# RWKV-7 chunk chain on one Trainium2 core: the next pair's projections at one place a chunk, and a chunk's output products one chunk later

## The chip, the core and the metric

One NeuronCore of a Trainium2 chip runs the whole program. Times are microseconds (us) of device time for one execution; lower is better. The engines run their own queues and meet at semaphores: TensorE (PE in the profile, its weight loads PEld), VectorE (DVE), ScalarE (ACT), GpSimd (POOL) and SyncE (SP), the latter two used here to issue DMAs. TensorE's clock is granted at one of two levels, 2.4 GHz (shown as 1.00) or 1.2 GHz (0.50).

## The reference

One layer of a hybrid decoder for 1024 prompt tokens and 8 sample tokens of width 1024. The part around the change is the RWKV-7 recurrence, 16 heads of 64, float32:

```python
def step(S, inp):                      # per token, per head; S is value x key
    r_t, w_t, k_t, v_t, kk_t, a_t = inp
    sa = jnp.einsum('bhvk,bhk->bhv', S, -kk_t)
    S = (S * w_t[:, :, None, :]
         + sa[..., None] * (kk_t * a_t)[:, :, None, :]
         + v_t[..., None] * k_t[:, :, None, :])
    o_t = jnp.einsum('bhvk,bhk->bhv', S, r_t)
    return S, o_t
...
proj = xn @ lp['w_in']                 # r, k, v, decay and rate inputs, gates
shifted = token_shift(proj[..., :N_SHIFT], prev @ lp['w_in'][:, :N_SHIFT], lp['mu'])
a = jax.nn.sigmoid((lp['a0'] + a_lo @ lp['a2']).astype(f32))
kk = kk / jnp.maximum(jnp.sqrt(jnp.sum(kk * kk, axis=-1, keepdims=True)), 1e-12)
```

Around it stand a gated linear attention (GLA) in four heads, the output projection and a SwiGLU feed-forward.

## The kernel before

Two heads (one of 64 rows each in the 128 partitions) make a pair; there are NP = 8 pairs. The 1024 tokens of a pair are cut into NC = 16 chunks of CR = 64 tokens. Within a chunk the recurrence is rewritten as small matmuls of 64x64 per head (HALVES are the two partition halves), and only the state is carried on from chunk to chunk.

Work on a pair has two phases. The first makes the pair's inputs: 81 projection matmuls (PRODUCTS, in order W, A, K, R, N, V over three blocks of tokens; W, A and N need one matmul a block, K, R and V eight), with side work on the other engines. The second (chunk_products, second_phase) transposes keys and values, builds the Gram matrices of every chunk and inverts them by doubling. Then the chain of 16 chunks runs. The loop is pipelined: in pass i, TensorE runs the chain of pair i-1 with the first phase of pair i laid between, then the second phase of pair i. The loop runs i = 1 to 7; ahead of it stands pair 0's own first and second phase, and behind it the chain of pair 7 with nothing laid between.

A chunk of the chain is three steps on TensorE, each followed by a short step on VectorE that TensorE's next one waits for:

- stage 0: AK x VTT + AR x S into bank 3 (gated by s_ready); VectorE copies it to RH (L1345).
- stage 1: Y x RH into bank 4 (gated by rhs_ready); VectorE copies it to U (L1348).
- stage 2: KTT x VTT + BTT x U into bank 5 (gated by u_ready), then the chunk's outputs, six matmuls into bank 6 or 7; VectorE makes the new state from bank 5, the decay DC and SD (L1352). SD is the old state scaled by ScalarE.

What lies between the steps is set by a table by hand. There are SLOTS = 48 slots, one a stage, and slot(m) spreads the first SPREAD = 75 products evenly over the first 47; the last six stand between the transposes. The side work has no order of its own: first_phase(i, s) on ScalarE and VectorE is called once a slot, after that slot's chunk_side, and each operation is done where s is the slot in which its product ended plus a fixed number. On ScalarE these are the tanh of W and A, the mixes of K, R and V with their neighbours (mix, which frees nothing yet), squares_of_k, inverse_length (table load, Ln, table load, Exp over all tokens) and the decays; on VectorE shift_block (which frees the bank of a mixed block), bound_k (which frees the bank of an N block, L1310), log_decay and rate, scale_k, kk (two products over 1032 columns, L1314 and L1316) and decayed_keys (L1320, L1321). A product with kt == 0 first waits (gate) until its bank is freed. Every engine works strictly in the order of its queue, so an operation that waits holds all that stand behind it.

## Time and profile before

| | us |
|---|---|
| median of 3 runs (3003.09 to 3005.94) | 3003.91 |
| profiled execution, its own time | 3008.99 |
| its span, first to last instruction | 3007.1 |
| TensorE busy | 2740.2 (91%) |
| VectorE busy | 886.5 (29%) |
| ScalarE busy | 589.7 (20%) |

The page has TensorE's busy share in 40 slices of 75 us. The GLA heads stand in the first nine, pair 0's first phase from about 666 us, the loop's seven passes from 786 to 1918, the last chain to 1970, and the output and feed-forward products behind. A pass of the loop can be told by its first copy L1345, at 951.5 for the second and 1114.6 for the third. The pass whose rows are shown is the second, from 950.7 on. The groups of lines on the page name nearly all matmuls L501, the line of the helper mm, so the stretches are read from timelines and windows, by time.

### The profile page before, as it was taken

How to read it: one execution, taken by the hardware profiler on the slowest of the kernel's cores; microseconds unless marked ns; L12 is line 12 of the kernel's file. 1: busy time of each engine (PE TensorE's matmuls, PEld its weight loads, DVE VectorE, ACT ScalarE, POOL GpSimd, SP SyncE). 2: the span in 40 equal slices, each digit the busy share in tenths (PEclk: the TensorE clock that was granted, in tenths of full speed). 3: DMA queues.
4: the chain of work that ended last, by engine and by line, in shares of the span. 5: the costliest groups of instructions: out<-in, count | busy, mean ns of one | idle time of the engine just before them, and what ended most of it. 6: DMA issues, size and time to landing. Idle time of an engine off the chain costs nothing.

```text
span 3007.1 us, 53897 instructions
## 1 busy us (share of the span) xinstructions
PE 2740.2 (91%) x23205; PEld 2051.7 (68%) x23205; DVE 886.5 (29%) x1624; ACT 589.7 (20%) x921; POOL 19.1 (1%) x26
## 2 busy tenths in 40 slices
PE   5979797979999999999999999828699999999997
PEld 3657575756666666757575756618699999986665
DVE  1121202024344353535253534472311111100001
ACT  2211212122130212121121212021322222200001
POOL 0000000000000000000000000010000000000000
PEclk8989897979898989999898989759899999999999
DMA  3010101010000000000000000012011111110111
GB/s 131 15 58 14 61 11 72 0 45 1 30 2 31 2 31 2 32 1 10 23 3 30 3 31 2 30 43 105 7 49 42 49 46 44 49 72 20 38 38 56
DMA packets 19272, 99.94 MB, mean 33 GB/s; under 512 B 4688, under 2 KB 4880, under 8 KB 15264
## 3 DMA queue, kind: packets, MB, share of 16 engines
q1 hardware_dynamic: 17472, 88.05, 8.1%
q0 software_dynamic: 1632, 9.21, 0.8%
q8 instruction: 159, 2.61, 0.4%
q14 instruction: 9, 0.07, 0.0%
HBM read 85.91 MB, written 11.34 MB: 32 GB/s over the span
## 4 chain that ended last, share of the span: by engine, by line
PE 89%; DVE 6%; issue 3%; ACT 2%; DMA 1%; SPq 0%; DVEq 0%; ACTq 0%
PE bank L501 89%; ACT arena L872 1%; DMA arena<-in_consts 0%; DVE arena L1262 0%; DVE arena L1264 0%; DVE arena L1416 0%; DVE arena L1175 0%; DVE arena L1552 0%; ACT L872 0%; DVE arena L1249 0%; DMA arena<-in_w_pair 0%; DVE merged_low L1482 0%; DVE arena L1571 0%; DVE x_low L1556 0%; DVE arena L1239 0%
## 5 line engine op out<-in xcount | busy, mean ns | idle before, releaser
L501 PE MATMUL bank<-arena 64*64 64x64 f32 (+9 forms) x19426 | 2143.0, 292 | 222.0 <-DVE arena L1510 58.0
L501 PEld LDWEIGHTS bank<-arena 64*64 64x64 f32 (+2 forms) x19426 | 1454.9, 155 | 908.2 <-issue 504.0
L501 PE MATMUL bank<-merged_high,gate_up_high 128*128 128x344 f32 x1056 | 338.6, 321 | 23.6 <-DVE gate_up_low L1541 23.6
L501 PE MATMUL bank<-x_low,gate_up_high 128*128 128x344 f32 x1056 | 338.0, 320 | 0.0
L501 PE MATMUL bank<-merged_high,gate_up_low 128*128 128x344 f32 x1056 | 337.9, 320 | 0.0
L872 ACT ACTIVATE arena<-arena 128x64 f32<-128x64 f32 (+7 forms) x289 | 178.2, 634 | 721.9 <-DVE arena L1567 309.5
L501 PEld LDWEIGHTS bank<-merged_high,gate_up_high 128*128 128x128 f32 x1056 | 199.0, 188 | 24.1 <-issue 24.1
L501 PEld LDWEIGHTS bank<-merged_high,gate_up_low 128*128 128x128 f32 x1056 | 199.1, 189 | 0.0
L501 PEld LDWEIGHTS bank<-x_low,gate_up_high 128*128 128x128 f32 x1056 | 198.9, 188 | 0.0
L872 ACT ACTIVATE arena<-bank,arena 128x348 f32<-128x348 f32 (+3 forms) x180 | 97.2, 548 | 350.9 <-PE bank L501 344.2
L872 ACT ACTIVATE arena<-bank 128x344 f32 (+4 forms) x114 | 51.4, 457 | 509.0 <-PE bank L501 309.1
L1541 DVE TENSOR_TENSOR gate_up_low<-arena,gate_up_high 128x1024 fp32r<-128x1024 f32 x44 | 53.8, 1225 | 307.7 <-ACT gate_up_high L1109 307.7
L872 ACT ACT_TABLE_LOAD x77 | 98.8, 1283 | 36.6 <-DVE arena L1310 19.1
L1567 DVE TENSOR_TENSOR arena<-bank,arena 128x344 f32 x24 | 12.4, 517 | 293.0 <-PE bank L501 293.0
L1109 ACT CAST gate_up_high<-arena 128x1024 fp32r<-128x1024 f32 x44 | 46.1, 1048 | 258.2 <-DMA arena<-in_w_gu 258.2
L1345 DVE COPY arena<-bank 128x64 f32<-128x64 f32 x128 | 28.7, 224 | 204.3 <-PE bank L501 204.1
L1352 DVE SCALAR_TENSOR_TENSOR arena<-bank,arena 128x64 f32<-128x64 f32 x128 | 36.3, 284 | 134.6 <-PE bank L501 134.1
L1423 DVE TENSOR_TENSOR arena<-bank,arena 128x512 f32<-128x512 f32 x80 | 55.3, 691 | 59.7 <-PE bank L501 58.8
L1439 DVE TENSOR_TENSOR arena<-arena,bank 128x512 f32<-128x512 f32 x64 | 43.9, 686 | 78.5 <-PE bank L501 78.5
L1348 DVE COPY arena<-bank 128x64 f32<-128x64 f32 x128 | 28.8, 225 | 129.5 <-PE bank L501 129.2
L501 PE MATMUL bank<-merged_high,wo_high 128*128 128x344 f32 x192 | 62.4, 325 | 4.6 <-DVE wo_low L1526 4.6
L1547 DVE TENSOR_TENSOR arena<-bank,arena 128x344 f32 (+1 forms) x66 | 33.9, 514 | 109.1 <-PE bank L501 109.1
(131 smaller groups left out, 1020.2 us busy)
## 6 DMA issues: line engine op xcount, KB each, us to landing
arena<-in_w_gu SPq DMA_DIRECT2D x44, 512.0 KB, 3.6
arena<-in_w_pair SPq DMA_DIRECT2D x8, 2112.0 KB, 8.1
arena<-in_w_gla SPq DMA_DIRECT2D x4, 3072.0 KB, 9.5
arena<-in_w_d SPq DMA_DIRECT2D x7, 1408.0 KB, 6.0
arena<-in_xT SPq DMA_DIRECT2D x16, 516.0 KB, 6.6
out_yT<-arena SPq DMA_DIRECT2D x8, 516.0 KB, 3.1
arena<-in_gla_s POOLq DMA_DIRECT2D x4, 1024.0 KB, 5.1
out_glas<-arena POOLq DMA_DIRECT2D x4, 1024.0 KB, 4.1
```

Of the source, the lines that this page charges most:

```text
L501: return nc.tensor.matmul(out, lhsT, rhs, start=start, stop=stop)
L872: return nc.scalar.activation(out, in_, func, bias=bias, scale=scale)
L1109: nc.scalar.copy(WGHR[q][:, :], WGL[q].rearrange("p k n -> p (k n)")).then_inc(gu_hi, 1)
L1345: V_.tensor_copy(RH, bank[3][:, 0:HD]).then_inc(rhs_ready, 1)
L1348: V_.tensor_copy(U, bank[4][:, 0:HD]).then_inc(u_ready, 1)
L1352: V_.scalar_tensor_tensor(SS[(c + 1) % 2], bank[5][:, 0:HD], DC[:, c:c + 1], SD, ALU.mult, ALU.add).then_inc(s_ready, 1)
L1423: V_.tensor_tensor(PP[:, cs, :], lx, over(CON[:, C_OFF + 64 * lv:C_OFF + 64 * lv + 64], 8), ALU.mult).then_inc(inv_c, 1)
L1439: V_.tensor_tensor(X_[:, cs, :], X_[:, cs, :], bank[5 + hf][:, :].rearrange("p (c t) -> p c t", t=CR), ALU.subtract).then_inc(inv_xr, 1)
L1541: V_.tensor_tensor(WGLR[q][:, :], WGL[q].rearrange("p k n -> p (k n)"), WGHR[q][:, :].bitcast(F32), ALU.subtract).then_inc(gu_lo, 1)
L1547: V_.tensor_tensor(ACTV[:, ft, c0:c0 + n], bank[b][:, 0:n], ACTV[:, ft, c0:c0 + n], ALU.mult).then_inc(out_of[b], 1)
L1567: V_.tensor_tensor(H[:, m, c0:c0 + n], bank[b][:, 0:n], H[:, m, c0:c0 + n], ALU.add).then_inc(out_of[b], 1)
```

## The change

- TensorE: the 48 slots are replaced by a table of 16 numbers, QUOTA, how many products stand behind each chunk (6, then mostly 5, with 3 in chunk 11 for the N products). All of a chunk's three steps come first, then its products.
- A chunk's six output matmuls (chunk_out) are taken out of the third step and stand in the next chunk, between its first and its second step; the last chunk's stand at its end.
- AK x VTT of the next chunk (own_keys) and KTT x VTT of this one need no result of the chain; they stand between the second step and the wait for U.
- ScalarE and VectorE: chunk_side handles a whole chunk, first_phase is called once a chunk, behind it, and the fixed numbers are in chunks now. The mixes are done in the chunk in which the product ends, not a slot later. The copy of the first eight chunks' outputs moves to chunk 8, the other behind chunk 15.

The core of the diff:

```diff
-        SLOTS = 3 * NC
-        SPREAD = len(PRODUCTS) - 6
+        QUOTA = [6, 5, 5, 5, 5, 5, 5, 5, 5, 4, 4, 3, 5, 5, 4, 4]
+        SPREAD = sum(QUOTA)
+        FIRST = [sum(QUOTA[:c]) for c in range(NC + 1)]
         def slot(m):
-            return m * (SLOTS - 1) // SPREAD if m < SPREAD else SLOTS
+            return next((c for c in range(NC) if m < FIRST[c + 1]), NC)
...
+            def own_keys(i, c):
+                for r in HALVES:
+                    mm(bank[3][r, 0:HD], AK[r, c, 0, :], VTT[r, c, :], True, False)
+            def chunk_out(i, c):
+                ob = bank[6 + c // 8]
+                cols = slice((c % 8) * CR, (c % 8 + 1) * CR)
+                for r in HALVES:
+                    mm(ob[r, cols], VTT[r, c, :], AK[r, c, 1, :], True, False)
+                    mm(ob[r, cols], SS[c % 2][r, :], AR[r, c, 1, :], False, False)
+                    last = mm(ob[r, cols], U[r, :], GT[r, c, :], False, True)
+                last.then_inc(o_done, 1)
+            def chunk_step(i, c):
+                if c == 0:
+                    own_keys(i, 0)
+                gate(s_ready, i * (NC + 1) + (c + 1))
+                for r in HALVES:
+                    last = mm(bank[3][r, 0:HD], AR[r, c, 0, :], SS[c % 2][r, :], False, True)
+                last.then_inc(rhs_done, 1)
+                if c:
+                    chunk_out(i, c - 1)
+                else:
+                    gate(inv_yr, i * 11 + 11)
+                gate(rhs_ready, i * NC + (c + 1))
+                for r in HALVES:
+                    last = mm(bank[4][r, 0:HD], Y[r, c, :], RH[r, :], True, True)
+                last.then_inc(u_done, 1)
+                for r in HALVES:
+                    mm(bank[5][r, 0:HD], KTT[r, c, :], VTT[r, c, :], True, False)
+                if c + 1 < NC:
+                    own_keys(i, c + 1)
+                gate(u_ready, i * NC + (c + 1))
+                for r in HALVES:
+                    last = mm(bank[5][r, 0:HD], BTT[r, c, :], U[r, :], False, True)
+                last.then_inc(s_done, 1)
+                if c + 1 == NC:
+                    chunk_out(i, c)
...
-                for s in range(SLOTS):
-                    chunk_step(i - 1, s // 3, s % 3)
-                    for m in range(SPREAD):
-                        if slot(m) == s:
-                            projection(i, m)
+                for c in range(NC):
+                    chunk_step(i - 1, c)
+                    for m in range(FIRST[c], FIRST[c + 1]):
+                        projection(i, m)
...
-                        if s == ends[job, b] + 1:
+                        if s == ends[job, b]:
                             mix(job, b, mu)
...
-                if s == ends["N", 2] + 7:
+                if s == ends["N", 2] + 3:
                     inverse_decays()
...
-                if s == ends["N", 2] + 5:
+                if s == ends["N", 2] + 3:
                     kk()
-                if s == ends["N", 2] + 9:
+                if s == ends["N", 2] + 4:
                     decayed_keys()
```

The order on TensorE, before, around chunk 12 of the loop. 64x64 are the chain's matmuls, 128x344 the N products, 128x348 those of V block 0; a name in brackets is the semaphore waited for.

```order
L501 MATMUL bank<-arena 64x64 [waits rhs_ready]
L501 MATMUL bank<-arena 64x64
L501 MATMUL bank<-arena 128x344 [waits bank1_evacuated]
L501 MATMUL bank<-arena 64x64 [waits u_ready]
L501 MATMUL bank<-arena 64x64 x9
L501 MATMUL bank<-arena 128x344 [waits bank2_evacuated]
L505 REGISTER_ALU
L501 MATMUL bank<-arena 128x348 [waits bank0_evacuated]
L505 REGISTER_ALU
L501 MATMUL bank<-arena 64x64 [waits state_ready]
L501 MATMUL bank<-arena 64x64 x3
```

The same place after:

```order
L503 MATMUL bank<-arena 128x344 [waits bank2_evacuated]
L507 REGISTER_ALU
L503 MATMUL bank<-arena 64x64 [waits state_ready]
L503 MATMUL bank<-arena 64x64 x7
L507 REGISTER_ALU
L503 MATMUL bank<-arena 64x64 [waits rhs_ready]
L503 MATMUL bank<-arena 64x64 x5
L503 MATMUL bank<-arena 64x64 [waits u_ready]
L503 MATMUL bank<-arena 64x64
L507 REGISTER_ALU
L503 MATMUL bank<-arena 128x348 [waits bank0_evacuated]
L503 MATMUL bank<-arena 128x348 x4
```

Between any two waits of the chain stood one or two projections; now all three waits of a chunk follow each other with small matmuls alone, and the projections stand in a row behind.

ScalarE, before, from the inverse length on. 128x64 is the scaling of the state, 128x348 from a bank the mix of V block 0, 128x1024 the inverse decays.

```order
L872 ACT_TABLE_LOAD [waits bank2_evacuated,bank1_evacuated]
L872 ACTIVATE arena<-arena 128x1032 [waits bank0_evacuated]
L872 ACT_TABLE_LOAD
L872 ACTIVATE arena<-arena 128x1032 [waits k_square_logs_ready]
L1008 REGISTER_ALU
L872 ACTIVATE arena<-arena 128x64 [waits state_ready]
L961 REGISTER_ALU
L872 ACTIVATE arena<-bank,arena 128x348 [waits bank2_evacuated,bank0_done]
```

After:

```order
L885 ACTIVATE arena<-bank,arena 128x348 [waits bank2_evacuated,bank0_done]
L986 REGISTER_ALU
L885 ACT_TABLE_LOAD [waits bank2_evacuated,bank1_evacuated]
L885 ACTIVATE arena<-arena 128x1032 [waits bank0_evacuated]
L885 ACT_TABLE_LOAD
L885 ACTIVATE arena<-arena 128x1032 [waits k_square_logs_ready]
L1019 REGISTER_ALU
L885 ACTIVATE arena<-arena 128x64 [waits state_ready]
```

The mix of V block 0 stood behind the inverse length and stands ahead of it now.

VectorE, before, around the two products of kk (L1314, L1316):

```order
L1345 COPY arena<-bank 128x64 [waits rhs_done]
L1348 COPY arena<-bank 128x64 [waits u_done]
L1314 SCALAR_TENSOR_TENSOR arena<-arena 128x1032 [waits k_inverse_length_ready]
L1316 TENSOR_TENSOR arena<-arena 128x1032 [waits kk_ready]
L1150 REGISTER_ALU
L1352 SCALAR_TENSOR_TENSOR arena<-bank,arena 128x64 [waits state_scaled,state_update_done,vector_step]
```

After:

```order
L1368 SCALAR_TENSOR_TENSOR arena<-bank,arena 128x64 [waits state_scaled,state_update_done]
L1313 REGISTER_ALU
L1315 SCALAR_TENSOR_TENSOR arena<-bank,arena 128x348 [waits mu_ready]
L1334 SCALAR_TENSOR_TENSOR arena<-arena 128x1032 [waits k_inverse_length_ready]
L1336 TENSOR_TENSOR arena<-arena 128x1032 [waits kk_ready]
L1170 REGISTER_ALU
L1362 REGISTER_ALU [waits vector_step]
L1363 COPY arena<-bank 128x64 [waits rhs_done]
```

They stood ahead of a state update; they stand between a state update and the next chunk's first copy now, with V block 0 ahead of them.

## Rows read from the trace of the kernel before

**Rows 1.** The page: TensorE's clock in 40 slices; chain by engine
```profile
PEclk8989897979898989999898989759899999999999
...
PE 89%; DVE 6%; issue 3%; ACT 2%; DMA 1%; SPq 0%; DVEq 0%; ACTq 0%
```

**Rows 2.** Windows, TensorE: stretch, us, busy (passes), granted clock, DMA share, GB/s
```profile
950.70:969.20 18.50, 18.46 (x93) 0.50 0.01 2
969.30:1036.10 66.80, 66.80 (x573) 1.00 0.00 1
...
675.00:700.00 25.00, 25.00 (x86) 0.99 0.00 0
```

**Rows 3.** Timeline, first TensorE row of a loop pass: start, us, idle before
```profile
950.74 9.63 PE L501 MATMUL bank<-arena 64*64 64x64 f32 x51 [5.40 <-issue]
```

**Rows 4.** Timeline, TensorE's weight loads in one chunk, full clock
```profile
1011.27 1.19 PEld L501 LDWEIGHTS bank<-arena 64*64 64x64 f32 x22 [0.48 <-issue]
1012.94 1.26 PEld L501 LDWEIGHTS bank<-arena 64*64 64x64 f32 x12 [0.48 <-issue]
1014.69 0.56 PEld L501 LDWEIGHTS bank<-arena 64*64 64x64 f32 x6 [0.48 <-issue]
1015.72 0.20 PEld L501 LDWEIGHTS bank<-arena 64*64 64x64 f32 x4 [0.48 <-issue]
```

**Rows 5.** Timeline, VectorE's copy of U in the same chunk
```profile
1015.07 0.23 DVE L1348 COPY arena<-bank 128x64 f32<-128x64 f32 x1 [1.38 <-PE bank L501]
```

**Rows 6.** Timeline, one chunk of the last pair
```profile
1950.35 0.48 PE L501 MATMUL bank<-arena 64*64 64x64 f32 x4 [0.41 <-DVE arena L1345]
1950.87 0.22 DVE L1348 COPY arena<-bank 128x64 f32<-128x64 f32 x1 [0.66 <-PE bank L501]
...
1951.24 2.00 PE L501 MATMUL bank<-arena 64*64 64x64 f32 x28 [0.41 <-DVE arena L1348]
1951.98 0.28 DVE L1352 SCALAR_TENSOR_TENSOR arena<-bank,arena 128x64 f32<-128x64 f32 x1 [0.88 <-PE bank L501]
```

**Rows 7.** Timeline, ScalarE: start of the inverse length; its Exp with a state scaling
```profile
1019.24 1.28 ACT L872 ACT_TABLE_LOAD   x1 [2.33 <-DVE arena L1310]
...
1022.91 1.30 ACT L872 ACTIVATE arena<-arena 128x1032 f32<-128x1032 f32 x2
```

**Rows 8.** Timeline, VectorE: an N block; the two kk products and what follows
```profile
1018.63 0.51 DVE L1310 TENSOR_SCALAR arena<-bank 128x344 f32<-128x344 f32 x1
...
1024.72 1.28 DVE L1314 SCALAR_TENSOR_TENSOR arena<-arena 128x1032 f32<-128x1032 f32 x1
1026.04 1.23 DVE L1316 TENSOR_TENSOR arena<-arena 128x1032 f32<-128x1032 f32 x1
1027.31 0.28 DVE L1352 SCALAR_TENSOR_TENSOR arena<-bank,arena 128x64 f32<-128x64 f32 x1
1027.51 0.57 DVE L1295 SCALAR_TENSOR_TENSOR arena<-bank,arena 128x348 f32<-128x348 f32 x1
```

**Rows 9.** Timeline, pair 0: TensorE's two waits and ScalarE's mix of V block 0
```profile
703.34 11.31 PE L501 MATMUL bank<-arena 128*128 128x344 f32 x38 [0.72 <-DVE arena L1298]
715.17 8.47 PE L501 MATMUL bank<-arena 64*64 64x64 f32 x140 [0.51 <-DVE arena L1321]
...
709.45 0.53 ACT L872 ACTIVATE arena<-bank,arena 128x348 f32<-128x348 f32 x1
```

**Rows 10.** Timeline and windows, TensorE, before the GLA heads: a wait and the clock behind
```profile
82.76 1.97 PE L501 MATMUL bank<-arena 16*128 16x348 f32 x6 [2.70 <-DVE arena L1203]
...
85.00:88.00 3.00, 3.00 (x6) 0.54 0.81 325
88.00:91.00 3.00, 3.00 (x10) 0.90 0.00 0
```

**Rows 11.** Windows, all engines, last pair: stretch, busy by engine, granted clock
```profile
1950.00:1960.00 10.00, 7.43 (x96) 6.47 (x96) 2.32 (x10) 1.04 (x3) 0.00 (x0) 0.50 0.01 2
```

More of the change, by code:

```diff
@@ L782, in _ @@
             with pe.Fori(1, NP) as i:
-                for s in range(SLOTS):
-                    chunk_step(i - 1, s // 3, s % 3)
-                    for m in range(SPREAD):
-                        if slot(m) == s:
-                            projection(i, m)
+                for c in range(NC):
+                    chunk_step(i - 1, c)
+                    for m in range(FIRST[c], FIRST[c + 1]):
+                        projection(i, m)
                 chunk_products(i, True)
-            for s in range(SLOTS):
-                chunk_step(NP - 1, s // 3, s % 3)
+            for c in range(NC):
+                chunk_step(NP - 1, c)
             for g in range(3):
@@ L1000, in first_phase, with chunk_scale, out_copy @@
                     inverse_length()
-                if s == ends["N", 2] + 7:
+                if s == ends["N", 2] + 3:
                     inverse_decays()
-            def chunk_side(i, s):
-                c = s // 3
-                if s % 3 == 0:
-                    act.wait_ge(s_ready, i * (NC + 1) + (c + 1))
-                    f(SD, SS[c % 2], ACT.Copy, scale=DC[:, c:c + 1]).then_inc(s_scaled, 1)
-                if s % 3 == 2 and c % 8 == 7:
-                    act.wait_ge(o_done, i * NC + (c + 1))
-                    nc.scalar.copy(O[:, (c - 7) * CR:(c + 1) * CR], bank[6 + c // 8][:, :]).then_inc(o_ready, 1)
+            def chunk_scale(i, c):
+                act.wait_ge(s_ready, i * (NC + 1) + (c + 1))
+                f(SD, SS[c % 2], ACT.Copy, scale=DC[:, c:c + 1]).then_inc(s_scaled, 1)
+            def out_copy(i, hf):
+                act.wait_ge(o_done, i * NC + (8 * hf + 8))
+                nc.scalar.copy(O[:, 8 * hf * CR:(8 * hf + 8) * CR], bank[6 + hf][:, :]).then_inc(o_ready, 1)
             def norm_square(i, job):
@@ L1035, in second_phase @@
                         if m == 2:
-                            first_phase(i, SLOTS + 1)
+                            first_phase(i, NC)
                 if previous:
@@ L1047, in _, with chunks @@
             act.wait_ge(p_start, 1)
-            for s in range(SLOTS):
+            for s in range(NC):
                 first_phase(0, s)
             second_phase(0, False)
+            def chunks(i, following):
+                for c in range(NC):
+                    chunk_scale(i, c)
+                    if c == 8:
+                        out_copy(i, 0)
+                    if following is not None:
+                        first_phase(following, c)
+                out_copy(i, 1)
             with act.Fori(1, NP) as i:
                 act.wait_ge(p_start, i + 1)
-                for s in range(SLOTS):
-                    chunk_side(i - 1, s)
-                    first_phase(i, s)
+                chunks(i - 1, i)
                 second_phase(i, True)
-            for s in range(SLOTS):
-                chunk_side(NP - 1, s)
+            chunks(NP - 1, None)
             act.wait_ge(sv_done, 1)
@@ L1324, in first_phase @@
                     for dst, job, rest in ((K, "K", P_CMUK), (R, "R", P_CMUR), (V, "V", P_CMUV)):
-                        if s == ends[job, b] + 1:
+                        if s == ends[job, b] + 1 or (s == NC + 1 and ends[job, b] == NC - 1):
                             shift_block(dst, job, b, rest)
@@ L1328, in first_phase @@
                         bound_k(b)
-                if s == ends["W", 2] + 2:
+                if s == ends["W", 2] + 1:
                     log_decay()
-                if s == ends["A", 2] + 4:
+                if s == ends["A", 2] + 2:
                     rate()
@@ L1459, in _ @@
             begin(0)
-            for s in range(SLOTS):
+            for s in range(NC):
                 first_phase(0, s, step)
@@ L1465, in _ @@
                 begin(i)
-                for s in range(SLOTS):
-                    chunk_side(i - 1, s)
-                    first_phase(i, s, st)
+                for c in range(NC):
+                    chunk_side(i - 1, c)
+                    first_phase(i, c, st)
                 second_phase(i, True, st)
                 end(NP - 1)
-            for s in range(SLOTS):
-                chunk_side(NP - 1, s)
+            for c in range(NC):
+                chunk_side(NP - 1, c)
             centre(NP - 1, J_WO - 1, step)
```

59 lines of the change are left out of this document (14 added, 45 removed).

## Prediction

> **What bounds the kernel now.** I read the page first. TensorE ends the chain of waits for 89% of the span, and its granted clock dips once in every pair of heads [rows 1]. So what counts is the time of TensorE's own queue, idle or at half rate, in seven loop passes, the first pair and the last pair. The windows of one loop pass come next [rows 2]: for 18.5 us after the loop's start the granted clock is 0.50 (1.2 GHz), for the next 66.8 us 1.00 (2.4 GHz), with TensorE busy throughout. What comes before the low stretch is 5.40 us in which TensorE idles at the loop's branch [rows 3]. The change leaves that. In the chunk phase (85.4 us of a pass, 950.7 to 1036.1) TensorE never waits for VectorE: every copy hides under projections. Only the last pair, which has none, shows the bare waits [rows 6], at a clock of 0.50 [rows 11].
>
> **Prices.** Each float32 matmul is two passes in the trace. A projection pass costs 25.00 / 86 = 0.29 us at full clock [rows 2]. The weight loads of one chunk at full clock start its three steps [rows 4]: 1.67 us for 20 small passes and 2 projection passes, 1.75 for 8 and 4, 1.04 for 4 and 2. Less 0.29 a projection pass this leaves 1.09, 0.59 and 0.46 us for 20, 8 and 4 small passes, that is some 0.04 a pass and 0.30 for the turn to projections and back. The whole chunk with 4 projections takes 4.45 us.
>
> A bare wait: in the last pair (clock 0.50) the U product starts at 1950.35, VectorE copies at 1950.87, the next product starts at 1951.24 [rows 6], so 0.89. At full clock the U product starts at 1014.69 and its copy at 1015.07, 0.38 later [rows 4, 5], and then 0.37 as above: 0.75 us.
>
> **Two turns fewer, two waits more.** New chunk at full clock: state product to U product 0.75 (the 16 passes with the postponed outputs need 0.30 less than the 20, about 0.63, so they fill that wait nearly), U product to state update 0.75 (8 passes, about 0.35, fill half of it), state update, turn and n projections to the next chunk 1.04 + 0.58 (n - 1). With n = 4 that is 4.28 against 4.45: **-0.17 us a chunk, -2.7 a pass**. Two turns give 0.60 back and the two waits, chiefly the second, take 0.4. The third wait (state update) is covered by 4 or 5 projections. Bounds: no wait shows at all, -0.6 a chunk; waits of the last pair's length (0.89), +0.1. I take the full-clock rows, since 13 of 16 chunks run there.
>
> **The same queue, later on other engines.** ScalarE and VectorE now do a chunk's side work after all three of the chunk's waits. Three places no longer fit.
>
> Chunk 12. Its first product (V, block 0) waits until the bank of the N product is bounded (L1310, 0.51 us [rows 8]), which VectorE now does only after the state update of chunk 12, 0.28 us long. The product could start some 0.15 after the update matmuls and starts 1.15 after: **+1.0 a pass** (0.5 to 1.2).
>
> Chunk 14. ScalarE must first mix V block 0, which is the third product of chunk 13, and only then runs load, Ln, load, Exp and the state scaling, 1019.24 to 1024.21, 4.97 us [rows 7]. Counted from the first update matmul of chunk 13: the sixth projection pass starts at 1.8 (1.04 + 4 x 0.29, less 0.4, my estimate of the way from the last projection pass to the next small one) and is done half a us later, the mix runs 2.3 to 2.85 (0.53 [rows 9]), state scaling of chunk 14 done at 7.8. Chunk 14's update is complete at 5.2 (3.36 for five products, two waits of 0.75, 0.38), so the new state comes at 8.15, while chunk 15's first product is due at 4.86 + 2.78 = 7.64 and starts at 8.3: **+0.65** (0 to 1.5).
>
> Chunk 15. Behind that state update VectorE has V block 0 (0.57, of which some 0.1 overlaps) and the two 1032-wide products, 1024.72 to 1027.31, 2.59 us [rows 8], and only then chunk 15's first copy: free at 11.1, wanted at 8.3 + 0.38 = 8.7: **+2.4** (0.5 to 3). Before, the same two products also delayed a state update (1027.31), but projections lay under it.
>
> **The clock.** In that last wait TensorE has only the 12 output passes: idle about 2.3 us and thinly used for 5. A wait of 2.70 us followed by little work took the clock from 1.00 to 0.54 [rows 10]. So I expect a fall at the end of the chunk phase in nearly every pass, over 3 to 7 us, under products that fill the queue at half rate: **+2.2** (0 to 6). At the loop's start the other way: five products stand in an unbroken row in chunk 1, and after the fall in [rows 10] unbroken products had the clock at 0.90 within 6 us, while broken ones need the 18.5 us of [rows 2]. I take 3 us less at half clock, **-1.3** (-5 to 0).
>
> The Trainium skill, in "TensorE: Matmul & The Clock Gate" under HAM oscillation, shows the fall for waits of 3 to 5 us between groups of matmuls. By that a wait of 2.3 us would cause none and the +2.2 would go; the 2.70 us of [rows 10] speak against it, and the trace decides.
>
> Per pass: -2.7 + 1.0 + 0.65 + 2.4 + 2.2 - 1.3 = +2.25, over seven passes +15.8.
>
> **First pair** (no chain, but the same side work by chunk). The mix of V block 0 ran right behind the Exp, at 709.45 [rows 9]; now the 4.7 us of inverse length follow the mix instead. The keys come about 3.5 us later: 4.7, less the wait of 0.72 at 703.34, which goes, and 0.5 of V block 0, which VectorE now has done by then. TensorE already waited 0.51 for them at 715.17 [rows 9]: now some 4.5 in all, +3.4, and a clock fall as above, +3: **+6.4** (3 to 12).
>
> **Last pair**, at clock 0.50. Before, a chunk is TensorE's 0.48 + 0.41 + 2.00 + 0.41 = 3.30 us [rows 6]. After: 1.0 for the 16 passes (0.06 each by the 28 in 2.00 us less the tail), 0.89, and update to state to next product 0.94 (0.74 to the state update at 1951.98, taken from its first of 8 passes; with only 4 passes ahead 0.52, then 0.28 and 0.14): 2.85 to 2.9. **-6** over 15 chunks (-4 to -8). Before, the outputs lay under the state update; now they lie under the first copy, and the key products under the second.
>
> Nothing changes in the DMAs: SyncE's and GpSimd's waits are the same and neither is on the chain.
>
> Sum: +15.8 + 6.4 - 6 = **+16 us**. On the profiled execution (3008.99, span 3007.1) that gives 3025; the median of the runs shown is 3003.91, 5.1 lower, so **3020 us**.
>
> **Rivals.** (a) The clock does not fall at the ends of the chunk phases: -15.4 for seven passes, giving 3005, within 0.2% of before. For it: the wait is shorter than in any row that shows a fall. (b) Faster: the clock returns inside chunk 0, whose six W and A products now also stand in one row, so that half rate lasts 8 us instead of 15. That is worth a further 3.5 us a pass, -24: 2996, and 2980 together with (a). It decides from some 6 us less of half rate per pass than I assume. Against it: W and A use 64 of 128 rows each, and such products stand in the stretch of [rows 2] that stays at 0.50. (c) The fall lasts through the transposes and the inverse, where matmuls are small as in the last pair, which runs at 0.50 [rows 11]: 5 us more a pass, 3055. Against it: in that phase TensorE is busy without gaps and merge-gate products lie between. (d) The move does nothing but reorder (waits as long as the turns saved): that is (a).
>
> **How the numbers follow.** Forecast 0.44, (a) 0.16, (b) 0.23, (c) 0.17. The range 2990 to 3046 takes in the forecast with its bounds, all of (a), most of (b) and the near end of (c). A measurement of this kernel can tell 0.2% (6 us): faster 0.23, same 0.16, slower 0.61.
>
> **What would show it.** In the trace after: weight loads of 64x64 starting once a chunk after projections; TensorE idle before the U product about 0.1 us and before the update about 0.3, 112 times each; a chunk of four products in 4.3 us and five in 4.9. Waits of TensorE of some 1 us on L1330 (chunk 12), 0.6 on the state and over 2 us on the first copy of chunk 15, seven times, behind ACT's state scaling. Clock 0.50 just before the transposes, and for some 15 us instead of 18.5 at the loop's start. Passes of some 164 to 165 us instead of 162; last pair 43 instead of 49 us. It is wrong if ScalarE has the inverse length done before chunk 14's update, or if the clock follows other rules than the two waits I read it from.

## The result, and the profile after

| | before | after |
|---|---|---|
| median of the runs, us | 3003.50 (3000.11 to 3005.94, 4 runs) | 3042.42 (3040.32 to 3045.89, 4 runs) |
| ratio, 95% interval | | 1.0129 [1.0114, 1.0144] |
| profiled execution, us (span) | 3008.99 (3007.1) | 3041.79 (3040.2) |

The change costs 39 us, 1.3%. The forecast was slower, at 3020: the sign and the range held, the size did not.

The page of the changed kernel, its slices of the granted clock and its chain by engine, answers to [rows 1]:

```profile
PEclk9989797979998999989898989958899999999999
...
PE 85%; DVE 7%; issue 4%; ACT 3%; DMA 1%; DVEq 0%; SPq 0%; ACTq 0%
```

TensorE fell from 89% to 85% of the chain; VectorE, ScalarE and issue rose by a point each, as rounded. Here are TensorE's rows of one loop pass (timeline; the second pass, as in the rows of before): start, us, tiles and passes, and in brackets the idle before and who ended it.

```profile
961.34 0.78 PE L503 MATMUL bank<-arena 64*64 64x64 f32 x8 [5.40 <-issue]
962.53 5.10 PE L503 MATMUL bank<-arena 64*64 64x64 f32 x24 [0.41 <-DVE arena L1363]
968.84 1.49 PE L503 MATMUL bank<-arena 64*128 64x346 f32 x2 [1.21 <-ACT arena L885]
971.50 8.67 PE L503 MATMUL bank<-arena 64*128 64x338 f32 x46 [1.16 <-ACT arena L885]
...
991.11 4.68 PE L503 MATMUL bank<-arena 64*64 64x64 f32 x42 [0.18 <-DVE arena L1365]
...
1029.06 4.41 PE L503 MATMUL bank<-arena 128*128 128x348 f32 x38 [0.89 <-DVE arena L1330]
...
1042.04 0.82 PE L503 MATMUL bank<-arena 64*64 64x64 f32 x16 [0.67 <-DVE arena L1368]
1045.34 0.45 PE L503 MATMUL bank<-arena 64*64 64x64 f32 x8 [2.48 <-DVE arena L1363]
1046.08 6.05 PE L503 MATMUL bank<-arena 64*64 64x64 f32 x56 [0.29 <-DVE arena L1365]
```

The 5.40 us at the branch are those of [rows 3]. A middle chunk (991.11), against the three steps of [rows 4], shows one wait of 0.18 us, before the state update, and none before the U product. The waits in chunks 12 (1029.06), 14 (1042.04) and 15 (1045.34) are the three that the prediction named. The two of 1.2 us for ScalarE in chunk 0 it did not name, and before they are not there.

The windows of TensorE over this pass and one stretch of a later one (stretch, us, busy and passes, granted clock, DMA share, GB/s) answer to [rows 2]:

```profile
961.20:978.20 17.00, 14.07 (x73) 0.50 0.01 2
978.40:1046.50 68.10, 61.35 (x577) 1.00 0.00 1
1046.60:1049.90 3.30, 3.30 (x14) 0.50 0.05 15
1050.00:1060.00 10.00, 9.51 (x145) 1.00 0.01 2
...
1125.40:1145.60 20.20, 14.40 (x74) 0.50 0.01 2
```

The clock is at 0.50 for 17 us behind the first matmul of this pass and of the five that follow; there it falls some 3 us earlier, while TensorE still idles at the branch, so that the whole stretch is over 20 us. In the first pass it lasts 10 us. The clock falls a second time behind the wait of 2.48 us, for 3.4 us. That second fall comes in all seven passes. In [rows 2] TensorE was busy throughout its stretch at 0.50; here it idles 3 of 17 us.

The starts of VectorE's first copies (L1345 before, L1363 after) cut a pass into its chunks. I read them from the timelines of both kernels; "to the transposes" is from the last of them to ScalarE's first copy of a transposed block (L1033 before, L1046 after).

| us | before | after |
|---|---|---|
| first copy of the first loop pass | 786.54 | 795.84 |
| chunks 0 to 2, mean of 7 passes | 22.22 | 22.99 |
| chunks 3 to 11 | 44.22 | 41.58 |
| chunk 12 / 13 / 14 | 5.06 / 5.05 / 5.25 | 5.81 / 4.87 / 7.57 |
| chunk 15 to the transposes | 3.41 | 7.22 |
| chunk phase, mean of 7 | 85.22 | 90.04 |
| second phase, passes 1 to 6 | 77.0 to 77.4 | 76.8 to 77.2 |
| last pair, 15 chunks | 48.48 | 40.47 |

The rows do not hold the same work: chunks 0 to 2 have 16 projection products (15 before), chunks 3 to 11 have 41 (43) and chunks 12 to 15 have 18 (17), at 0.58 us each at full clock. The sum over a chunk phase has no such shift.

So +9.3 us in the first pair, +4.82 x 7 = +33.8 in the loop's chunk phases, -1.1 in the second phases together, -8.0 in the last pair: +34, where the spans differ by 33.1.

### The profile page after: what moved, and what is told of

It reads as the page before. It is cut to its first block, busy times and chain, and to the rows that moved or that the text cites. A ratio compares the mean times of both kernels' runs of the same rounds, so it can differ in the third digit from the quotient of the medians.

```text
span 3040.2 us, 53904 instructions
## 1 busy us (share of the span) xinstructions
PE 2708.1 (89%) x23205; PEld 2079.9 (68%) x23205; DVE 887.2 (29%) x1624; ACT 583.7 (19%) x921; POOL 19.1 (1%) x26
## 4 chain that ended last, share of the span: by engine, by line
PE 85%; DVE 7%; issue 4%; ACT 3%; DMA 1%; DVEq 0%; SPq 0%; ACTq 0%
PE bank L503 85%; ACT arena L885 2%; DVE arena L1365 1%; ACT L885 1%; DMA arena<-in_consts 0%; DVE arena L1282 0%; DVE arena L1336 0%; DVE arena L1284 0%; DVE arena L1432 0%; DVE arena L1334 0%; DVE arena L1195 0%; DVE arena L1568 0%; DVE arena L1269 0%; DVE merged_low L1498 0%; DMA arena<-in_w_pair 0%
## 5 line engine op out<-in xcount | busy, mean ns | idle before, releaser
L503 PE MATMUL bank<-arena 64*64 64x64 f32 (+8 forms) x19426 | 2111.3, 290 | 287.2 <-DVE arena L1526 58.1
L503 PEld LDWEIGHTS bank<-arena 64*64 64x64 f32 (+1 forms) x19426 | 1483.5, 155 | 913.1 <-issue 485.4
L1363 DVE COPY arena<-bank 128x64 f32<-128x64 f32 x128 | 28.8, 225 | 319.6 <-PE bank L503 318.6
L885 ACT ACT_TABLE_LOAD x77 | 98.8, 1283 | 17.5 <-PE bank L503 14.2
L1315 DVE SCALAR_TENSOR_TENSOR arena<-bank,arena 128x348 f32<-128x348 f32 (+2 forms) x72 | 40.8, 567 | 86.0 <-ACT arena L885 85.1
```

The lines of the kernel that those rows point to most:

```text
L503: return nc.tensor.matmul(out, lhsT, rhs, start=start, stop=stop)
L885: return nc.scalar.activation(out, in_, func, bias=bias, scale=scale)
L1315: ins = V_.scalar_tensor_tensor(dst[:, c0:c0 + m], bank[b][:, 0:m], par1(rest), T0[:, c0:c0 + m], ALU.mult, ALU.add)
L1363: V_.tensor_copy(RH, bank[3][:, 0:HD]).then_inc(rhs_ready, 1)
```

## The experiments

All eleven kernels compute the whole of the reference. Each ratio is to the kernel before, which ran beside them; the last two columns are of one profiled execution of each kernel.

| kernel | median, us | ratio [95%] | chunk phase, mean | last pair |
|---|---|---|---|---|
| after | 3042.42 | 1.0129 [1.0114, 1.0144] | 90.04 | 40.47 |
| e1_length_first | 3007.35 | 1.0005 [0.9996, 1.0015] | 85.64 | 43.07 |
| e2_bound_early | 3045.40 | 1.0132 [1.0117, 1.0148] | 90.21 | 42.39 |
| e3_tanh_order | 3017.96 | 1.0039 [1.0023, 1.0054] | 86.67 | 42.40 |
| e4_all_three | 2982.48 | 0.9920 [0.9906, 0.9933] | 83.00 | 42.89 |
| e5_outputs_only | 3011.47 | 1.0020 [1.0010, 1.0029] | 85.59 | 48.68 |
| e6_outputs_back | 3092.36 | 1.0296 [1.0279, 1.0313] | 96.88 | 41.77 |
| e7_bound_behind_shift | 2975.95 | 0.9902 [0.9886, 0.9918] | 81.58 | 37.89 |
| e8_kk_split | 2983.32 | 0.9933 [0.9920, 0.9947] | 82.58 | 42.89 |
| e9_unrolled | 2940.62 | 0.9790 [0.9775, 0.9805] | 81.20 | 41.46 |
| e10_chain_only | 2997.94 | 0.9982 [0.9972, 0.9992] | 84.82 | 42.75 |
| e11_best_unrolled | 2937.27 | 0.9769 [0.9753, 0.9785] | 80.63 | 43.04 |

The theory: the moved chain and projections cost nothing as such, and the excess is a few waits, each made by the order of side work on ScalarE or VectorE. The rival: with its projections at one place a chunk is slower in itself, and waits only move when one is taken away.

### Inverse length ahead of the mix of V block 0

```diff
# ScalarE, first_phase(i, s)
+if s == ends["N", 2] + 2:
+    inverse_length()
 for b in range(3):
     ...
             mix(job, b, mu)
 ...
-if s == ends["N", 2] + 2:
-    inverse_length()
```

> The changed kernel with one line moved: in slot 13 ScalarE runs the inverse length (Ln and Exp of EM, 1.30 us each) ahead of the mix of V block 0, not behind it. Theory A (the wait is ScalarE's order): the mix waits for PE's V block 0, and Ln and Exp stand behind it, so the state copy's scaling of chunk 14 is 2.5 us late; ahead of the mix they start some 1.3 to 2.4 us earlier. Chunk 14 falls from 7.57 to 4.9 us, PE's 2.48 us wait there goes, the clock then stays at 1.00 to the end of the chunk phase, and the last chunk up to the first transpose copy falls from 7.21 to some 5.5 us. That is -4.3 us a pass, -30 over seven passes, and -5 to -6 in the first pair, where PE's 4.66 us wait and the 3.4 us at 0.50 behind it have the same cause: about 3006 us. Rival B (what stands at one place a chunk is too much for the other engines there, in whatever order): the mix and the shift of V block 0 are now late instead and chunk 14 stays above 6.8 us, the clock still falls to 0.50 at the ends, and the time stays at 3035 us or above. Rival C (the wait goes, but the clock falls all the same, since the wait is not what takes it down): chunk 14 at 4.9, the stretches at 0.50 of 3.4 us remain; about 3020 us.

Measured 3007.35 us, 35.1 below the changed kernel. These are the rows of ScalarE and VectorE in the changed kernel that the edit is about (timeline, chunks 13 to 15); they answer to [rows 7, 8]:

```profile
1035.96 0.55 ACT L885 ACTIVATE arena<-bank,arena 128x348 f32<-128x348 f32 x1 [7.09 <-PE bank L503]
1036.54 1.28 ACT L885 ACT_TABLE_LOAD   x1
1037.83 1.06 ACT L885 ACTIVATE arena<-arena 128x1032 f32<-128x1032 f32 x1
1038.91 1.28 ACT L885 ACT_TABLE_LOAD   x1
1040.20 1.30 ACT L885 ACTIVATE arena<-arena 128x1032 f32<-128x1032 f32 x2
...
1041.61 0.28 DVE L1368 SCALAR_TENSOR_TENSOR arena<-bank,arena 128x64 f32<-128x64 f32 x1 [3.24 <-ACT arena L885]
1041.81 0.57 DVE L1315 SCALAR_TENSOR_TENSOR arena<-bank,arena 128x348 f32<-128x348 f32 x1
1042.30 1.28 DVE L1334 SCALAR_TENSOR_TENSOR arena<-arena 128x1032 f32<-128x1032 f32 x1
1043.61 1.23 DVE L1336 TENSOR_TENSOR arena<-arena 128x1032 f32<-128x1032 f32 x1
1044.97 0.22 DVE L1363 COPY arena<-bank 128x64 f32<-128x64 f32 x1
```

The mix waits for V block 0 until 1035.96. Load, Ln, load and Exp follow it without a gap, then the scaling of the state (the second of the "x2"). VectorE waits 3.24 us for that scaling, and the shift and both kk products stand before the next first copy. With the inverse length first, the timeline of ScalarE and TensorE in the same stretch is this:

```profile
1019.70 1.28 ACT L885 ACT_TABLE_LOAD   x1 [0.98 <-DVE arena L1330]
...
1025.81 0.55 ACT L885 ACTIVATE arena<-bank,arena 128x348 f32<-128x348 f32 x1 [1.37 <-PE bank L503]
...
1032.45 0.45 PE L503 MATMUL bank<-arena 64*64 64x64 f32 x8 [0.47 <-DVE arena L1363]
```

and the window of TensorE over chunks 13 to 15 and the first transposes:

```profile
1025.00:1045.00 20.00, 18.99 (x235) 1.00 0.01 3
```

The whole inverse length runs while the mix would still be waiting: ScalarE even idles 1.37 us between the two. Chunk 14 takes 4.84 us (7.57), TensorE's wait is 0.47 (2.48), and the clock stays at 1.00. Chunk 15 to the transposes takes 5.58 (7.22), all of the 1.64 difference being the clock, since the work there is the same. ScalarE's order alone so made most of both waits; what VectorE's shift and kk products cost by themselves is the 0.47 us that is left. First pair: first copy at 788.8, 7.0 earlier. The theory's 3006 stands. Rivals B and C fall, C because the clock did not fall once the wait was gone.

### bound_k of block 0 one slot earlier

```diff
# VectorE, first_phase(i, s, st)
-if s == ends["N", b] + 1:
+if s == ends["N", b] + (b > 0):
     bound_k(b)
```

> The changed kernel with bound_k of block 0 one slot earlier on VectorE (slot 11 in place of 12), so that the first V block of chunk 12 needs not wait for it. Theory A: chunk 12 (copy to copy) was 5.81 us where a chunk of five products takes 4.87; it falls to 4.9, -0.9 us a pass, -6.6 us in all: about 3036 us. PE's waits of 0.89 us on that line go. Rival B: in slot 11 bound_k waits itself for PE's last product of the chunk and holds up the first copy of chunk 12, which costs what it gains: within 2 us of 3042.

Measured 3045.40, no gain. Neither theory had the mechanism. Chunk 12 fell to 4.87 us as theory A says, but chunk 11 rose by 0.95. VectorE and TensorE in chunk 11 of this kernel (timeline):

```profile
1024.19 0.52 DVE L1330 TENSOR_SCALAR arena<-bank 128x344 f32<-128x344 f32 x1 [0.66 <-PE bank L503]
1024.62 0.55 DVE L1315 SCALAR_TENSOR_TENSOR arena<-bank,arena 128x330 f32<-128x330 f32 x1
1025.09 0.22 DVE L1318 SCALAR_TENSOR_TENSOR arena<-bank,arena 128x8 f32<-128x8 f32 x1
...
1025.45 2.06 PE L503 MATMUL bank<-arena 128*128 128x344 f32 x30 [0.72 <-DVE arena L1318]
```

The loop over blocks put the bound ahead of the shift of R block 2, and that shift frees the bank of N block 2. The wait moved one chunk up. A rival that I had not written down, found by the trace.

### The tanhs in TensorE's order

```diff
# ScalarE, first_phase(i, s)
 for b in range(3):
     if s == ends["W", b]:
         tanh(LD, "W", b, P_HW0)
+for b in range(3):
     if s == ends["A", b]:
         tanh(A, "A", b, P_HA0)
```

> The changed kernel with ScalarE's six tanhs of slot 0 in the order in which PE ends their products (W0, W1, W2, A0, A1, A2), not W0, A0, W1, A1, W2, A2. Theory A (the miss of the loop head is this order): PE's two waits of 1.2 us in chunk 0 go; chunk 0 falls from 11.25 to 8.9 us. The engine is then busy earlier and the stretch at 0.50 at the head of a pass ends no later than now, so a part between none and half of it is paid back in chunks 1 and 2: -1.2 to -2.4 us a pass, -8 to -17 over seven passes, -2.3 in the first pair: 3023 to 3032 us. Rival B: the waits only move, to the K projection's first block, which needs the bank that tanh A0 frees, and chunk 0 keeps over 10.5 us: 3038 us or more. Rival C: without these waits the stretch at 0.50 ends some 3 us earlier as well, as the prediction had it: up to -4 us a pass, 3012 us.

Measured 3017.96, 24.5 below the changed kernel: between theory A and rival C. TensorE's first rows of the same pass (timeline):

```profile
953.80 0.73 PE L503 MATMUL bank<-arena 64*64 64x64 f32 x8 [5.26 <-issue]
954.93 16.17 PE L503 MATMUL bank<-arena 64*64 64x64 f32 x98 [0.41 <-DVE arena L1364]
```

and the windows of two heads:

```profile
951.30:968.20 16.90, 13.98 (x74) 0.51 0.01 2
1115.50:1132.40 16.90, 13.86 (x74) 0.50 0.01 2
```

Both waits are gone. In the changed kernel ScalarE took W0, A0, W1, A1, W2, A2 while TensorE computes W0, W1, W2, A0, A1, A2: the tanh of W1 stood behind that of A0, and TensorE's A1 waits for the bank that the tanh of W1 frees. The chunk phase is 3.37 us shorter, 2.37 of it the two waits. Chunk 0 alone falls from 11.26 to 8.15 us in passes 3 to 7, and the clock is at 0.50 through all of it in both kernels, so another 0.7 us went with the two breaks themselves; no more than some 0.3 a pass is left for the clock there. In the first pass the clock does not fall at the head at all, as it does in the other kernels.

### The three together

> The changed kernel with the three edits together (inverse length ahead of the mix of V block 0, bound_k of block 0 in slot 11, tanhs in PE's order). Theory A (three separate waits, each ScalarE's or VectorE's order, and nothing in the projections' places as such costs): the gains add: -36, -6.6 and -10 to -19 us, 2981 to 2990 us, below the kernel before at 3003.5 by 0.5% or more. Rival B (a chunk with its projections at one place is slower in itself): the waits go and others come, and the sum stays above 3003 us. By what the changed kernel's trace shows, chunks 3 to 11 take 41.6 us where before they took 44.2, which speaks for A.

Measured 2982.48, 59.9 below the changed kernel, where the single gains sum to 35.1 + 24.5 - 3.0 = 56.6. The effects add, and the kernel is 0.8% faster than before. That settles the main question: the waits were faults of order on two engines, not the price of one place.

### Bound behind the shift

```diff
# VectorE, first_phase(i, s, st), beside the edits of e4_all_three
-    if s == ends["N", b] + 1:
+    if s == ends["N", b] + 1 and b:
         bound_k(b)
+if s == ends["N", 0]:
+    bound_k(0)
```

> The kernel with the three edits together, but bound_k of block 0 stands in slot 11 behind VectorE's shift of R block 2, not ahead of it. With it ahead, chunk 12 fell from 5.81 to 4.87 us but chunk 11 rose by 0.95: TensorE waited 0.72 us for that shift, which frees the bank of N block 2. Theory A (an order on VectorE, nothing else): both chunks are now short, chunks 3 to 11 take 41.6 us and chunk 12 4.9: -0.9 us a pass, -6.6 us against 2982.5, so 2976 us. Rival B (the wait moves a second time, to the first copy of chunk 12, which then stands behind the bound): less than 0.3 us a pass, 2980 us or above.

Measured 2975.95, 6.5 below the three together; the two intervals overlap, so the traces have to tell. In them chunks 3 to 11 take 41.58 us (42.53) and chunk 12 4.88 (4.87). What e2 could not show is so shown: the wait was worth 0.95 us a pass. In the profiled execution, which was 6.4 us below its median, the clock also stayed at 1.00 longer in the last pair.

### The kk step split

```diff
# VectorE: the second product of kk() moves from slot 14 to slot 15, ahead of decayed_keys()
     V_.scalar_tensor_tensor(K, K, par1(P_KK), EM, ...).then_inc(kk_ready, 1)
-    dve.wait_ge(kk_ready, i + 1)
-    st(V_.tensor_tensor(A, K, A, ALU.mult))
...
 if s == ends["N", 2] + 4:
+    rate_kk()
     decayed_keys()
```

> As the run with the bound behind the shift, and VectorE's two 1032-wide products of the kk step (1.28 and 1.23 us) no longer both stand ahead of the first copy of chunk 15: the second runs one slot later. Theory A: what is left in chunk 14 over the 4.28 us of four products (4.84) is this stall, 0.47 us of wait before TensorE's U product: -0.4 us a pass, -3 us: 2973 us. Rival B: the second product now delays the decayed keys and with them the gram products behind the transposes: the gain is paid back in the second phase (77.0 us), or more than that: 2976 us or above. The prediction had put +2.4 us a pass on this stall, which the kernel with three edits shows as 0.47: so at most 0.5 us a pass can go.

Measured 2983.32: 7.4 us worse, rival B, and the chunk phase is 1.00 us longer. TensorE (timeline, chunk 15):

```profile
1025.64 8.47 PE L503 MATMUL bank<-arena 64*64 64x64 f32 x140 [1.29 <-DVE arena L1344]
```

Chunk 14 falls to 4.27 us (from 4.84), but the keys are ready later and TensorE waits 1.29 us for them (L1344): chunk 15 to the transposes takes 6.94 instead of 5.58. VectorE has no slack of 1.2 us before the second phase.

### The parts of the chain by themselves

e5 is the kernel before with only the outputs postponed; e10 adds the own-key products, so that it has the changed kernel's chain with projections at three places; e6 is the changed kernel with the outputs put back.

```diff
# e5: TensorE, kernel before
 if stage == 0:
     ...
     last.then_inc(rhs_done, 1)
+    if c:
+        chunk_out(i, c - 1)
 if stage == 2:
     ...
     last.then_inc(s_done, 1)
-    (the six output products)
+    if c + 1 == NC:
+        chunk_out(i, c)
```

> The kernel before with one part of the change alone: a chunk's six output products stand behind the right-hand side of the following chunk (the last chunk's behind its own state); projections stay in three places a chunk, and so do the products of the chunk's own keys. Theory A (by the trace of before): in a loop pass projections fill the places anyway, so a chunk there gains nothing or little, 0 to 0.1 us each; in the last pair, where nothing stands beside, a chunk falls from 3.23 us to 2.7 or 2.9 at half clock: -5 to -8 us; time 2993 to 3000 us. Rival B: the outputs stand between the right-hand side and U's product, where VectorE's copy takes 0.3 us, and six of them are longer than that, so every loop chunk pays 0.1 to 0.2 us: +11 to +22 us, 3008 to 3018 us.

```diff
# e6: TensorE, changed kernel
-if c:
-    chunk_out(i, c - 1)
-else:
+if c == 0:
     gate(inv_yr, i * 11 + 11)
...
-if c + 1 == NC:
-    chunk_out(i, c)
+chunk_out(i, c)
```

> The changed kernel with one part undone: a chunk's six output products stand again at its end, behind its state product; the projections and the own-key products stay where the change puts them. Theory A (the postponement is what shortens the last pair, and it fills a wait in a loop pass): the last pair's 15 chunks rise from 40.5 us to 44 to 48, and in a loop pass PE waits for the right-hand side's copy 0.15 to 0.3 us more in each chunk while the outputs stand beside the state copy that was hidden by projections: 0 to +0.2 us a chunk, 0 to +22 us; time 3046 to 3072 us. Rival B: the outputs are as well placed at the end, where they cover the state's copy before the projections begin, and only the last pair's loss of 3 to 8 us shows.

```diff
# e10: TensorE, e5 and
 if stage == 0:
+    if c == 0:
+        own_keys(i, 0)
...
 if stage == 1:
     ...
+    (KTT by VTT of chunk c, from stage 2)
+    if c + 1 < NC:
+        own_keys(i, c + 1)
```

> The kernel before with both moves of the chain's small products (outputs behind the following chunk's right-hand side, the own-key products ahead of the wait that they need not take part in), and the projections still at three places a chunk. With the outputs alone moved, the last pair stayed at 48.7 us and a loop pass at 85.5. Theory A (what shortens the last pair is the own-key products, which leave the chain; what shortens a loop pass is the one place of the projections): the last pair falls to 40 to 43 us as in the changed kernel, the loop passes stay at 85 to 86 us since projections cover every copy already: -6 to -8 us against 3005: 2997 to 3001 us. Rival B (the chain moves also pay in a loop pass, and the one place is what costs): passes of 84 us or less, 2990 us or below. Rival C: two lone products between projections cost a turn of tiles more each time: passes of 87 us or more, 3010 us or above.

Measured 3011.47, 3092.36 and 2997.94. The last pair tells who shortens it: 48.5 us before, 48.7 with the outputs alone, 42.8 with the own-key products too, 41.8 with the own-key products but not the outputs. It is the own-key products (AK by VTT and KTT by VTT), which leave the path from state to state. At a clock of 0.50 a chunk there takes 3.30, 3.36, 2.93 and 2.87 us in this order. So postponing the outputs costs 0.06 a chunk in the last pair, and I had credited it with part of the gain; theory A of e5 was wrong there, and so was that of e6, by which the last pair would rise to 44 to 48 us. The time of e5 is the one that rival B forecast, but not for its reason: a loop chunk pays 0.02 us (85.59 against 85.22 a pass), not 0.1 to 0.2.

In the loop the outputs decide, but only at one place. TensorE in two chunks of e6 (timeline):

```profile
988.48 4.19 PE L503 MATMUL bank<-arena 64*64 64x64 f32 x30 [0.18 <-DVE arena L1362]
993.09 0.56 PE L503 MATMUL bank<-arena 64*64 64x64 f32 x12 [0.42 <-DVE arena L1360]
```

The wait of 0.42 us for the right-hand side is what the postponed outputs cover in the changed kernel. A chunk of five products takes 5.35 us instead of 4.87, and e6 loses 6.84 us a pass. I had put the price at 0 to 0.2 us a chunk and the time at 3046 to 3072; it is 0.48. With three places (e5, e10) projections cover every copy already, and the same move gains nothing (e5 is 0.2% slower than before).

e10 against e7 shows the one place together with its side work, set right: 84.82 against 81.58 us a pass, 22 us in the medians. e10 came out by its theory A (2997 to 3001), and its rival B falls.

### The loop written out

```diff
# TensorE, beside the edits of e8_kk_split (e9) or of e7_bound_behind_shift (e11)
-with pe.Fori(1, NP) as i:
+for i in range(1, NP):
     for c in range(NC):
         chunk_step(i - 1, c)
```

> As the run with the kk step split, and TensorE's loop over the pairs is written out as seven passes, without a branch. Theory A (the 5.40 us of idle at the head of a pass are the branch, and it is this idle that brings the clock to 0.50 for the 13 to 17 us behind it): the idle goes and the clock stays at 1.00 from chunk 0 on, so chunks 0 and 1 fall from 8.15 and 7.1 us to some 5 each: -5.4 and -5.5 us a pass, -76 us: 2897 us. Rival B (the idle goes, the clock falls at the same place for another reason, such as the W and A products with half their rows): -5.4 a pass, 2935 us. Rival C (the idle is not the branch but the wait for another engine at its own loop head, or code that is fetched either way): 2960 us or above.

> The changed kernel with inverse length first, tanhs in TensorE's order, bound_k of block 0 behind the shift of R block 2, the kk step whole as in the changed kernel, and TensorE's loop over the pairs written out. The run with the kk step split took 42.7 us less when its loop was written out, and splitting the step had cost 7.4 us. Theory A (the two are separate): 2976 - 43 = 2933 us, 2930 to 2936. Rival B (the split's cost came from where the clock fell in that program, not from the decayed keys): 2938 us or above. By the traces the first of the eight phases ends 1.37 us later in each pass with the split and chunk 14 0.57 sooner, so 0.8 of the 1.06 us a pass is the keys' and the rest the clock's: 2935.

Measured 2940.62 and 2937.27; e11 is 2.3% faster than the kernel before and 3.5% faster than the changed one. e11 comes out between its theories (2936 and 2938). A head that keeps the clock at 1.00, of which each of the two traces has one, makes its chunk phase 4 to 5 us shorter, so such sums cannot be told apart to a microsecond or two. TensorE in e9 at the head of the third pass (timeline):

```profile
1090.46 0.56 PE L503 MATMUL bank<-arena 64*64 64x64 f32 x12 [1.18 <-DVE arena L1369]
1091.20 14.14 PE L503 MATMUL bank<-arena 64*64 64x64 f32 x86 [0.18 <-DVE arena L1371]
```

and the windows of that head and of the second pass's:

```profile
1092.20:1102.20 10.00, 10.00 (x48) 0.50 0.01 2
...
941.00:955.00 14.00, 13.01 (x108) 1.00 0.01 2
```

The idle of 5.4 us is gone and the second phase takes 72.0 us instead of 77.0: it was the branch. But in five of the six heads that had the branch the clock falls all the same, for 10 us where e8 has 14 to 17. So rival B is near (2935) and theory A is far (2897): the branch alone is not what takes the clock down here. Why the second pass kept 1.00 (chunks 0 and 1 in 5.75 and 4.87 us) with the same wait of 1.19 us at its head stays open, and so does why the first pass of e3, which has no branch ahead of it, kept 1.00 where that of every other kernel fell.

## Why the prediction was right and wrong

Here are the terms of a pass, forecast and measured. What three chunks at the head would take at full clock is an estimate: 15.15 us before (3 x 5.05, the length of chunk 2) and 15.2 after (4.87 twice, and 5.45 for chunk 0 with its six products). What they take beyond that is put down to the head. The first line of the table is 76.4 us after (15.2, 41.58, 4.87, 4.87, 4.28 and, from e1, 5.58) less 78.1 before; the rounded terms miss the sum by 0.05.

| us a pass | forecast | measured |
|---|---|---|
| 16 chunks at full clock, side work in time | -2.7 | -1.8 |
| chunk 12 | +1.0 | +0.94 |
| chunks 14 and 15 | +3.05 | +3.29 |
| fall of the clock behind them | +2.2 | +1.64 |
| loop's head | -1.3 | +0.7 |
| sum | +2.25 | +4.82 |

**Price of a chunk: right for 15 of 16.** Forecast 4.28 us with four products and 4.86 with five; measured 4.27 (chunk 14 of e8, where nothing else waits) and 4.87. The waits are split otherwise than I wrote: none before the U product (0.1 forecast), 0.18 before the update (0.3). Chunk 15 is the exception, and the prediction gave it the same -0.17: it has two sets of outputs now, 24 passes for 12, and takes 5.58 us to the transposes even in e1, with one product more, where it took 3.41. Beside that product it is 1.8 us above the forecast; 0.8 of them come back because chunk 14, with four products, took 5.25 before and not 4.45.

**Chunk 12: right.** +1.0 forecast, 5.81 against 4.87 is +0.94; e7 took it away.

**Chunks 14 and 15: right.** 0.65 + 2.4 = 3.05 forecast; the rows show 0.67 and 2.48, and chunk 14 is 3.29 over 4.28. Engine, line and length were as forecast, and e1 shows the cause: ScalarE's order. With that mended VectorE's lump, which the prediction gave the 2.4, costs 0.47.

**The fall of the clock behind it: right.** +2.2 forecast for each pass, 1.64 measured, at seven places of seven. In "TensorE: Matmul & The Clock Gate", HAM oscillation, the Trainium skill shows the fall for waits of 3 to 5 us; a wait of 2.48 us was enough here, so rival (a) fell.

**The loop's head: wrong, and this is most of the error.** -1.3 forecast, +0.7 measured: 2.0 us a pass, 14 of the 18 us by which the seven passes (15.8 forecast) missed their 33.8. The step that failed is "Three places no longer fit": there was a fourth, chunk 0, where the prediction put no wait and took the six W and A products to "stand in one row". On TensorE they do. I followed VectorE's and ScalarE's order by slots at chunks 12 to 15, but not inside slot 0, where the loop over blocks interleaves W and A. TensorE waits 2.37 us there, at half clock, and e3 shows that this order costs 3.37 us a pass. With it mended a pass costs +1.45 us over before and the kernel takes 3018 us, for 2.25 and 3020 in the forecast.

The term by the clock was right in itself, once the waits are gone. These are TensorE's windows at 0.50 in the third pass of before, after and e3, from its first matmul on:

```profile
1113.80:1129.70 15.90, 15.86 (x82) 0.50 0.01 2
...
1128.40:1145.60 17.20, 14.40 (x74) 0.50 0.01 2
...
1118.10:1132.60 14.50, 14.06 (x75) 0.50 0.01 2
```

Over passes 2 to 7 such a stretch lasts 16.3 us on average before (13.7 to 18.5), 17.2 after and 14.1 in e3; the 18.5 us of [rows 2], which the prediction took for every pass, is the longest of them. In these passes of e3 chunks 0 to 2 take 20.00 us where they took 21.80, and the head's term comes to -1.8.

**First pair: mechanism right, size under.** The wait for the keys, forecast 4.5, is this row of the changed kernel, which answers to the second of [rows 9]; the two ahead of it are the tanhs' order.

```profile
668.25 1.49 PE L503 MATMUL bank<-arena 64*128 64x346 f32 x2 [1.17 <-ACT arena L885]
670.90 33.56 PE L503 MATMUL bank<-arena 64*128 64x338 f32 x102 [1.16 <-ACT arena L885]
...
720.75 10.73 PE L503 MATMUL bank<-arena 64*64 64x64 f32 x140 [4.66 <-DVE arena L1341]
```

The clock is at 0.50 for 6.8 us around the start of that last row and again for 3.4 us later. It shows in the row's length (10.73 us, 8.47 before) and in that of the next 958 passes up to the loop's chain (49.54, 48.07 before): 3.7 us for the 3 forecast. e1 takes back 7.0 of the +9.3, for which the forecast was +6.4. e3 takes back 2.6, which the forecast did not have: the same missed order.

**Last pair: more than forecast.** -8.0 for -6. One chunk of it at half clock, answering to [rows 6] and the clock of [rows 11]:

```profile
1976.38 2.46 PE L503 MATMUL bank<-arena 64*64 64x64 f32 x32 [0.47 <-DVE arena L1368]
1976.90 0.23 DVE L1363 COPY arena<-bank 128x64 f32<-128x64 f32 x1 [0.66 <-PE bank L503]
1977.99 0.23 DVE L1365 COPY arena<-bank 128x64 f32<-128x64 f32 x1 [0.87 <-PE bank L503]
1978.88 0.28 DVE L1368 SCALAR_TENSOR_TENSOR arena<-bank,arena 128x64 f32<-128x64 f32 x1 [0.66 <-PE bank L503]
```

From 1976.90 to 1979.82 it takes 2.93 us (2.85 to 2.9 forecast), so 15 x 0.37 = 5.6. The rest is that the first five chunks ran at 1.00, at 2.28 us each, where before the first did (2.52) and a part of the second. Where the clock falls in this pair differs from kernel to kernel (37.9 to 43.1 us for the same chain), and no run tells what sets it.

**Rivals.** (b), a head that is faster, had its premise on TensorE alone; with the order mended (e3) half rate still lasts 14 to 15 us behind a pass's first matmul in six of seven passes, where (b) had 8. (c), a fall that lasts into the transposes, did not come: 1.00 from 1050 on.

## What to carry to other kernels

When several steps are merged into one, the side engines get their work in one lump, and what counts is the order inside the lump: for each engine, write down the order in which the bottleneck engine produces the results and the order in which they are consumed, down to the blocks of the first slot. Two lines in the wrong order on ScalarE cost 59.6 us here, each undone by itself, and hid a change that gains 28 us once they and one line on VectorE (e7) are set right. And before moving an operation earlier, look at what it then stands ahead of (e2, e8): put it behind whatever frees a buffer that the bottleneck waits for.

## What the runs showed of the hardware

- A wait of TensorE of 2.48 us, with short work around it, took the granted clock from 1.00 to 0.50 for 3.4 us in seven of seven passes; with 0.47 us at the same place (e1) it stayed at 1.00 in all seven.
- The branch of TensorE's loop costs 5.0 us a pass (second phase 77.0 against 72.0 us with the loop written out). I had not expected that the clock falls behind it even when the idle is gone: in five of the six heads of e9, behind a longest wait of 1.2 us.
- ScalarE's table load took 1.28 us in a row of Ln and Exp, and the next operation began 0.01 us behind it. The Trainium skill, in "ScalarE: Activation LUTs" under What ACT_TABLE_LOAD costs, gives 1283 ns and a drain of some 1380 ns more for every switch. The load agrees with these rows, and the drain does not show: from mix to Ln there are 1.32 us.
